# Scores of two attention steps issued together, over five rotating PSUM banks

## The diff under test

It acts in all mixed slots but the first. Score banks, product groups and TensorE transposes there take turns over five banks (two mm, two sc, tp) in program order. The scores of two steps, four banks and 16 matmuls, are issued as one front, then their four exponentials and masks. The 16 fronts of a slot are placed every 58/16 = 3.625 product groups, behind the group of that number; the four backs of a front follow two and three groups later (the last one four groups later where a front straddles two head pairs), ahead of a front that falls on the same group. The ops of the pooling mixer go one to every second group.

```diff
--- before.py
+++ after.py
@@ -398,7 +398,7 @@
             s = n % NRING
             return ring[s], b_ring[s]
 
-        cnt = dict(stat=0, mm=0, sc=0, P=0, hb=0, tmp=0)
+        cnt = dict(stat=0, mm=0, sc=0, P=0, hb=0, tmp=0, rot=0)
 
         def rms_begin(src, b_src):
             i = cnt["stat"] % 8
@@ -429,12 +429,16 @@
             return rms_end(rms_begin(src, b_src), src, b_src, gb, extra_reads)
 
         def transpose_to(hb, b_hb, dst3, b_dst):
+            tt, btt = tp[:], b_tp
+            if wide["rot"] and not wide["on"]:
+                m_, btt = next_rot()
+                tt = m_ if m_.dtype == BF16 else m_.bitcast(BF16)
             for k in range(8):
-                T.op("pe", lambda: nc.tensor.transpose(tp[:, k * 128:(k + 1) * 128], hb[:, k * 128:(k + 1) * 128],
+                T.op("pe", lambda: nc.tensor.transpose(tt[:, k * 128:(k + 1) * 128], hb[:, k * 128:(k + 1) * 128],
                                                        ident[:]),
-                     reads=[b_hb, b_id], writes=[b_tp], mark=(k == 7))
-            T.op("dve", lambda: nc.vector.tensor_copy(out=dst3, in_=tp[:].rearrange("p (k t) -> p k t", k=8)),
-                 reads=[b_tp], writes=b_dst)
+                     reads=[b_hb, b_id], writes=[btt], mark=(k == 7))
+            T.op("dve", lambda: nc.vector.tensor_copy(out=dst3, in_=tt.rearrange("p (k t) -> p k t", k=8)),
+                 reads=[btt], writes=b_dst)
 
         tr_sem = [dsem(f"trsem{i}") for i in range(NHB)]
 
@@ -452,12 +456,20 @@
             cnt["tmp"] += 1
             return tmp[i], b_tmp[i]
 
-        mm_all = [(m_, b_) for m_, b_ in zip(mm, b_mm)]
+        mm_all = [(m_[:], b_) for m_, b_ in zip(mm, b_mm)]
         mm_all += [(t_.rearrange("p a b -> p (a b)"), b_) for t_, b_ in zip(scb[:2], b_sc[:2])]
         mm_all += [(ob[2][:].rearrange("p a b -> p (a b)"), b_ob[2])]
-        wide = dict(on=False)
+        wide = dict(on=False, rot=False)
+        rot_all = mm_all[:4] + [(tp[:].bitcast(F32), b_tp)]
+
+        def next_rot():
+            i = cnt["rot"] % len(rot_all)
+            cnt["rot"] += 1
+            return rot_all[i]
 
         def next_mm():
+            if wide["rot"] and not wide["on"]:
+                return next_rot()
             i = cnt["mm"] % (5 if wide["on"] else 2)
             cnt["mm"] += 1
             return mm_all[i]
@@ -674,16 +686,24 @@
                                         pv_reads=[b_vm], obank=(8 + mh) % 3, first=(kc == 0), last=(kc == 1),
                                         post=(6 + mh // 2, hh) if kc == 1 else None))
 
-            def emit_front(bts):
+            def front_banks(bts):
                 fr = []
                 for bt in bts:
-                    si = cnt["sc"] % nsc
-                    cnt["sc"] += 1
+                    if wide["rot"]:
+                        m_, bs_ = next_rot()
+                        s_ = m_.rearrange("p (a b) -> p a b", a=4)
+                    else:
+                        si = cnt["sc"] % nsc
+                        cnt["sc"] += 1
+                        s_, bs_ = scb[si], b_sc[si]
                     pi = cnt["P"] % NPB
                     cnt["P"] += 1
                     bt["P"] = (Pbuf[pi], b_P[pi])
-                    fr.append((bt, scb[si], b_sc[si]))
-                n = len(bts[0]["qk"])
+                    fr.append((bt, s_, bs_))
+                return fr
+
+            def emit_qk(fr):
+                n = len(fr[0][0]["qk"])
                 for i in range(n):
                     for bt, s_, bs_ in fr:
                         sec, l, r = bt["qk"][i]
@@ -692,6 +712,8 @@
                             o2 = o2.rearrange("p (a b) -> p a b", a=r.shape[1])
                         T.op("pe", lambda: nc.tensor.matmul(o2, lhsT=l, rhs=r, start=True, stop=True),
                              reads=bt["qk_reads"], writes=[bs_], mark=(i == n - 1))
+
+            def emit_exp(fr):
                 for bt, s_, bs_ in fr:
                     P_, bP_ = bt["P"]
                     T.op("act", lambda: nc.scalar.activation(out=P_[:], in_=s_, func=AF.Exp, bias=bt.get("bias", 0.0)),
@@ -740,12 +762,33 @@
                 base = 14 * a if a < 4 else 56 + 4 * (a - 4)
                 for i in range(half):
                     pairs.append((batches[base + i], batches[base + half + i]))
+            n = len(pairs)
+            if wide["rot"]:
+                timed = []
+                per = 58.0 / (n // 2)
+                for i in range(n // 2):
+                    def front(i=i):
+                        frs = [front_banks(pr_) for pr_ in pairs[2 * i:2 * i + 2]]
+                        for fr in frs:
+                            emit_qk(fr)
+                        for fr in frs:
+                            emit_exp(fr)
+                        flush_post()
+
+                    timed.append((i * per, 1, front))
+                    bts = list(pairs[2 * i]) + list(pairs[2 * i + 1])
+                    straddle = pairs[2 * i][0]["last"]
+                    for k, off in enumerate((2, 2, 3, 4) if straddle else (2, 2, 3, 3)):
+                        timed.append((i * per + off, 0, lambda bt=bts[k]: (flush_post(), emit_back(bt))))
+                timed.sort(key=lambda t_: (int(t_[0] + 1e-6), t_[1]))
+                return [(int(t_[0] + 1e-6), t_[2]) for t_ in timed]
             items = []
-            n = len(pairs)
             for i in range(n + 1):
                 def item0(i=i):
                     if i < n:
-                        emit_front(pairs[i])
+                        fr = front_banks(pairs[i])
+                        emit_qk(fr)
+                        emit_exp(fr)
                     flush_post()
                     if i >= 1:
                         emit_back(pairs[i - 1][0])
@@ -936,7 +979,8 @@
         def slot_mix(j):
             nxt = j + 1 if j + 1 < NT else None
             first = (j == NHALO)
-            at = attn_items(j, 4 if first else 2)
+            wide["rot"] = not first
+            at = attn_items(j, 4)
             pool_ops = stage_pool(j)
             ff = [] if first else ffn_items(j - 1, nxt)
             n_at = len(at)
@@ -965,13 +1009,21 @@
                     T.dma("sp", gf_sem, gb_ffn[:], gbs[1])
                     T.dma("sp", gf_sem, gb_fin[:], gbs[2])
                     b_gf.w = (gf_sem.sem, gf_sem.val, "dma")
-                if ai >= n_at:
+                if first:
+                    if ai >= n_at:
+                        flush_post()
+                    want = min(n_at, -(-(g + 1) * n_at // n_mix))
+                    while ai < want:
+                        at[ai]()
+                        ai += 1
+                        if pool_ops and ai % 2 == 0:
+                            pool_ops.pop(0)()
+                else:
                     flush_post()
-                want = min(n_at, -(-(g + 1) * n_at // n_mix))
-                while ai < want:
-                    at[ai]()
-                    ai += 1
-                    if pool_ops and ai % 2 == 0:
+                    while ai < n_at and at[ai][0] * n_mix <= g * 58:
+                        at[ai][1]()
+                        ai += 1
+                    if pool_ops and g % 2 == 1:
                         pool_ops.pop(0)()
                 if nxt is not None:
                     if g % 14 == 2 and g // 14 < 4:
```

## What the kernel has to compute

```python
def reference(x, mem, g_mix, w_in, g_mem, w_mem_kv, w_pool, pool_scale, w_out, g_ffn, w_ff1, w_ff2, g_final):
    h = rmsnorm(x, g_mix[i])
    q, k, v, u, qm = jnp.split(h @ w_in[i], ...)                 # 512, 512, 512, 256, 256 columns
    # A) per head and per (window, dilation) in ((128, 1), (512, 4), (2048, 16)):
    s = jnp.einsum('nhbqd,nhbkd->nhbqk', qb, kb) * (Dh ** -0.5)
    s = jnp.where(valid, s + bias, -jnp.inf)                     # ALiBi on the true distance
    o = softmax(s) @ vb;  lse = log of the softmax denominator
    y_attn = sum over the three of softmax(lse) * o
    # B) trailing means over 2/4/8/16 tokens minus the token, a 64x64 map for each group
    y_pool = jnp.einsum('bsgc,gce->bsge', d, w_pool[i]) * pool_scale[i]
    # C) cross-attention into 256 memory tokens, 4 heads of 64
    sm = jnp.einsum('bshd,bmhd->bhsm', qm, km) * (HEAD_DIM ** -0.5)
    y_mem = jnp.einsum('bhsm,bmhd->bshd', softmax(sm), vm)
    x = x + concat(y_attn, y_pool, y_mem) @ w_out[i]
    a = jax.nn.relu(rmsnorm(x, g_ffn[i]) @ w_ff1[i])             # 1024 -> 4096
    x = x + (a * a) @ w_ff2[i]
    return rmsnorm(x, g_final)
```

## Where the time went without the edit

| | |
|---|---|
| time, median of 3 runs | 1797.7 us |
| the three times | 1656.76, 1797.7, 1898.51 us |
| span of the profiled execution, slowest core | 1647.0 us |
| own time of the profiled execution | not in the record; only its span is |
| spans of the eight cores | 1637.8 to 1647.0 us |
| mean granted TensorE clock | 0.981 to 0.984 of full speed |
| TensorE matmul busy | 1566.2 us (95%) |
| VectorE busy | 939.8 us (57%) |
| ScalarE busy | 747.7 us (45%) |
| TensorE's share of the chain that ended last | 83% |

### One profiled run, no edit

The page is one execution under the profiler, slowest core; times in us unless marked ns, Lnnn a source line. Parts: engine busy times, 40 slices in busy tenths (PEclk is TensorE's granted clock), DMA queues, the critical chain, the costliest instruction groups (busy, mean ns, idle before and its releaser), DMA issues.

```text
span 1647.0 us, 29998 instructions; the slowest of 8 cores (1637.8 to 1647.0 us)
## 1 busy us (share of the span) xinstructions
PE 1566.2 (95%) x10000; PEld 766.5 (47%) x10000; DVE 939.8 (57%) x1525; ACT 747.7 (45%) x1481; POOL 59.5 (4%) x103
## 2 busy tenths in 40 slices
PE   4997699989999999999999999999999999999997
PEld 2454444444455444554455444544455444444443
DVE  4656556645575565655575565655475556555434
ACT  3435724536255643556255533546245534453212
POOL 1000000000000000000000000000000010000000
PEclk9998699989999999999999999999999999999999
DMA  9999999996647466635746375645756385334532
GB/s 214 248 192 203 185 164 215 203 164 200 215 134 202 140 208 200 162 123 185 250 134 194 123 235 173 161 133 185 239 157 171 121 250 167 103 110 159 205 141 102
DMA packets 111188, 291.13 MB, mean 177 GB/s; under 512 B 48320, under 2 KB 70080, under 8 KB 88384
## 3 DMA queue, kind: packets, MB, share of 16 engines
q1 hardware_dynamic: 79248, 225.68, 43.9%
q0 software_dynamic: 31792, 63.54, 20.4%
HBM read 278.09 MB, written 39.85 MB: 193 GB/s over the span
## 4 chain that ended last, share of the span: by engine, by line
PE 83%; ACT 4%; DMA 4%; DVE 3%; issue 3%; another core or an unknown queue 2%; SPq 0%; ACTq 0%; DVEq 0%; POOL 0%; POOLq 0%
PE mm L468 30%; PE mm L906 25%; PE ob L718 7%; PE sc L468 6%; PE sc L693 4%; PE sc L839 3%; PE ob L468 3%; DMA ring<-wscratch 2%; PE ob L839 2%; PE mm L839 2%; DMA ring<-w_in 1%; ACT tmp L409 1%; PE tp L433 1%; ACT P L697 1%
## 5 line engine op out<-in xcount | busy, mean ns | idle before, releaser
L906 PE MATMUL mm<-ring,aT 128*128 128x512 bf16 x2048 | 479.3, 380 | 16.8 <-DMA ring<-wscratch 11.7
L468 PE MATMUL mm<-h2T,ring 128*128 128x512 bf16 x2080 | 486.3, 379 | 2.2 <-ACT yT L800 1.7
L697 ACT ACTIVATE P<-sc 128x512 bf16<-128x512 f32 x480 | 260.0, 596 | 237.3 <-PE sc L693 232.8
L887 DVE TENSOR_TENSOR aT<-tmp 128x512 bf16<-128x512 f32 x256 | 177.1, 692 | 239.8 <-ACT tmp L886 238.5
L906 PEld LDWEIGHTS mm<-ring,aT 128*128 128x128 bf16 x2048 | 193.3, 98 | 229.8 <-issue 33.7
L468 PEld LDWEIGHTS mm<-h2T,ring 128*128 128x128 bf16 x2080 | 194.9, 98 | 206.5 <-issue 7.3
L886 ACT ACTIVATE tmp<-mm 128x512 f32<-128x512 f32 x256 | 152.9, 597 | 292.5 <-PE mm L468 278.8
L911 DVE TENSOR_TENSOR x<-x,mm 128x512 f32<-128x512 f32 x248 | 170.4, 687 | 163.9 <-PE mm L906 161.3
L702 DVE TENSOR_TENSOR P<-P,E 128x512 bf16<-128x512 bf16 x448 | 183.2, 423 | 57.6 <-ACT P L697 50.6
L718 PE MATMUL ob<-P,Vd 128*128 128x128 bf16 x1792 | 175.5, 226 | 15.5 <-DVE P L702 11.1
L718 PEld LDWEIGHTS ob<-P,Vd 128*128 128x128 bf16 x1792 | 120.2, 100 | 82.7 <-issue 23.8
(11 more groups left out here) (109 smaller groups left out, 1057.1 us busy)
## 6 DMA issues: line engine op xcount, KB each, us to landing
ring<-wscratch SPq DMA_DIRECT2D x173, 1024.0 KB, 6.7
wscratch<-w_ff POOLq DMA_DIRECT2D x16, 1024.0 KB, 71.0
out<-x POOLq DMA_DIRECT2D x31, 512.0 KB, 7.3
x<-xh SPq DMA_DIRECT2D x28, 512.0 KB, 17.6
xa<-xh POOLq DMA_DIRECT2D x21, 512.0 KB, 6.2
x<-xh POOLq DMA_DIRECT2D x19, 512.0 KB, 13.4
Vd<-Vd SPq DMA_DIRECT2D x33, 192.0 KB, 6.4
xa<-xh SPq DMA_DIRECT2D x12, 512.0 KB, 14.4
```

The lines of the kernel that those rows point to most:

```text
L468: T.op("pe", lambda: nc.tensor.matmul(out_ap, lhsT=l, rhs=r, start=(i == 0), stop=(i == n - 1)), reads=reads, writes=[b_out], mark=(i == n ...
L697: T.op("act", lambda: nc.scalar.activation(out=P_[:], in_=s_, func=AF.Exp, bias=bt.get("bias", 0.0)), reads=[bs_], writes=[bP_])
L887: T.op("dve", lambda: nc.vector.tensor_tensor(out=aT[:, fl, :], in0=rt[:], in1=rt[:], op=ALU.mult), reads=[brt], writes=[b_aT[fl]])
L906: T.op("pe", lambda: nc.tensor.matmul(m_[:], lhsT=aT[:, fl, tc * 128:(tc + 1) * 128], rhs=rhs, start=(fl == 0), stop=(fl == 7)), reads=[b_ ...
```

## Expected

The prediction took TensorE to bound the kernel. 24 us saved, less 19 us of bank stalls and 5 us of bunched exponentials, came to nothing: likeliest 1656 us, range 1630 to 1800 us.

## Timing with the edit

Slower: a run takes 2.0% more time than it did.

The changed kernel took 1687.11 us (median of 4 runs, 1684.26 to 1689.21). Its ratio to the kernel before is **1.0197, 95% interval 1.018 to 1.0213**: slower by 2.0%.

A forecast was written before the change was run, and what follows sets the result against it.

The forecast's parts named there:

- What bounds the kernel: TensorE, busy for 1566.2 of 1647.0 us; only time it loses between matmuls can be won.
- The saving of 24 us: Entering and leaving half-height scores on TensorE costs 0.21 us; 16 fewer entries in each of seven slots, 112 x 0.21.
- 63 x 0.3 = 19 us back: Product groups behind fronts without value products ahead (9 of 16) stall about 0.3 us for their bank: 19 us lost.
- About 5 us: Bunched exponentials, four of about 0.54 us, delay some value products and squares: about 5 us more.
- The strongest way to slower: Bunched exponentials and masks delay evictions; 112 fronts stall TensorE 0.6 us each: 67 - 24 = 43 us, 1700 us; slower: 0.15.
- the likeliest case: Saving and losses cancel: 1656 us, the lowest of the times before; chance 0.73 of within 2%.

## Afterwards

### Why the prediction was wrong

**The main cause.** The kernel became 2.0% slower (1.0197, 1.018 to 1.0213) because TensorE now waits behind its score fronts: with four of five rotating banks taken by a front, the next product group must write the bank of the group just ahead of the front, and waits until ScalarE or VectorE has emptied it. That is about 50 us over 112 fronts, against 23 us saved in switches between scores and other matmuls; another 17 us are waits further on (9 between product groups, 8 of value products). Three runs carry this: a sixth bank in the rotation took the wait away (typically 0.12 us lost from scores to products) and brought the kernel to 1.0023, evicting only 128 of 512 columns ahead of each front took 21 us off the time, and the rotation with one-step fronts cost nothing (1651 us against 1657).

**What bounds the kernel: right.** TensorE does, and only lost time between matmuls could move. The same work of VectorE and ScalarE lies in a slot of 134 us that lay in one of 129 us.

**The saving of 24 us: right.** The prediction put an entry into the half-height scores at 0.11 us and the exit at 0.10 us. Measured, they are 0.096 and 0.121 us, and with six banks, where no wait hides it, the sum of entries and exits fell from 47.3 to 23.9 us. The Trainium skill (TensorEngine Tiling (Array Packing), Key Properties) says that changing the tiling mode drains the engine. The trace agrees in that time is lost at every such change, 0.096 us one way and 0.121 us back; that this time is a drain, no run shows.

**The step that failed: "63 x 0.3 = 19 us back".** The prediction let the product group behind a front wait 0.3 us for its bank, at the 63 fronts with no value products ahead. Measured, the term is 50 us. The mechanism was the right one, and its size was not, in three places.
- Each plain wait is 0.44 us behind a relu and 0.52 us behind a residual add, not 0.3 us. The eviction typically starts 0.34 to 0.37 us after the last matmul's slot (0.56 to 0.59 - 0.216) where the prediction reckoned 0.27 to 0.3, and it takes the 0.60 or 0.69 us that were read. From its end to the next matmul's start are another 0.15 us, and the sum had nothing for them. The front was reckoned rightly, 0.69 us against 0.67. With 54 such fronts this is 25 us.
- Fronts with value products ahead were taken to be free. Most are, but 7 of them (one a slot) wait 1.3 us, and 7 others without value products wait 1.6 us: the relu that is waited for stands on ScalarE behind the normalisations (Ln and Exp) of two heads, 1.3 us a head. That is 20 us, and the sum had nothing for it.
- The rest, some 5 us, lies at fronts that have value products ahead and still wait a little.

**"About 5 us" for bunched exponentials: too small.** Value products behind a product group lose 9.1 us instead of 0.8, and product groups behind one another 21.5 instead of 12.2, 17 us in all; smaller differences give 6 us back (all of TensorE's lost time rose by 38.5 us, and 50 - 23 + 17 - 6 = 38). The 9 us between product groups are the bank wait once more: six times the second product group behind a front waited 1.5 us for the front's first bank, whose exponential stood behind the normalisations of two heads, and with the sixth bank this wait was gone. Of the 8 us of value products 7.6 are six waits of 1.3 us for the masks of a front, and waits for masks rose from 11.1 to 15.7 us in all. What bunching alone adds to them was not tested by itself.

**The strongest way to slower** was put at 0.6 us for each of 112 fronts, 1700 us, by evictions queued behind bunched exponentials and masks. The average wait is 0.45 us. And the queue was the wrong one: a front is issued behind the product group of its place, so its exponentials stand behind the awaited eviction; what stood ahead of it was the normalisation. With its price of 43 us this was nearer the outcome than the likeliest case; it had been given 0.15. The measured 1687.11 us lie inside the stated 1630 to 1800 us, but by luck: the upper part of that range stood for the spread of the times before, and not for a loss by the change.

**What the order on ScalarE costs.** A front brings four exponentials at once. With value products moved between the scores of a front and the product group behind it, the waits of that group fell from 50 to some 15 us, and three stalls of 2 us a slot came in the second product group, for an exponential behind two normalisations (1.016). With the normalisations then moved behind two of the exponentials, these stalls went too, and value products and products waited for normalisations and squares (1.0108). Each order of the same ScalarE work met a deadline in another place, and none of the three brought the 23 us of saved switches out as time. Whether an order exists that does, stays open.

**A second forecast that failed**, made for the runs, was that the value products can spare a bank. With two instead of three the kernel before is slower by 3.84% (ratio 1.0364 to 1.0405), and waits for heads rose from 4.3 to 66.1 us. With the sixth bank, taken from the value products, they rose to 26.1 us; that is most of why it gave 1.0023 and not the 0.984 to 0.990 that were expected.

The Trainium skill (Perfetto Trace Analysis, Matmuls) advises that independent matmul groups rotate through different PSUM banks, so that the evacuation of one overlaps the next group's matmuls. The trace agrees, and adds what matters here: it is the distance in time between two uses of a bank that must cover the eviction. A front of four banks is 0.44 us of work and shortens that distance to 0.67 us from the end of the last matmul's slot, where eviction and its two handoffs typically need 1.11 to 1.17 us from the same point.

### What to carry to other kernels

Before several users share one rotation of banks, walk through it and write beside each take the TensorE time since that bank's last use; the smallest one must exceed eviction plus handoffs (here 1.1 us with an idle evicting engine), and short matmuls use up banks much faster than they use up time. Then add what can stand ahead of the eviction in its engine's program order, since queued pairs of operations (1.3 us each, two of them here) turned free fronts into stalls. A saving in switches can be real (23 us here) and still not shorten the kernel, when the engine that gained it only reaches its next wait for another engine sooner.

### What the runs showed of the hardware

- From the end of an eviction to the first weight load that waited for it: 0.11 us, for both a 0.69 us and a 0.27 us eviction on VectorE, and for a relu of 0.60 us on ScalarE. From the start of a group's last matmul to the start of its eviction, where the evicting engine was idle: 0.48 to 0.66 us, typically 0.56 to 0.59.
- An eviction of 128 instead of 512 columns is not a quarter: 0.28 us on ScalarE against 0.60, and 0.27 to 0.29 us on VectorE against 0.69.
- Two of the eight cores' traces of the changed kernel lack 173 of 10000 matmul records, the others none, and no weight load is missing anywhere. Some 82 of them are first matmuls behind a front, as the lost time from scores to products sums to 81.0 us on core 6 and 63.3 on core 1 ((81.0 - 63.3) / 0.216). Where no value products stand ahead of the front, the typical distance from the last score to the next matmul reads 0.81 us on core 6 and 0.65 us on core 1.
